# PSUM banks by age in place of a turn for each set, in a four-layer convolution and retention trunk on eight cores

## The edit

A group that is given a set now takes the bank of that set that was given away the longest time ago, whichever set it was given from; a bank that was never given away counts as oldest, and the lower number goes first. Fixed banks count as given away too. The 16 first modulation groups take theirs from `TAIL` in place of banks 0 to 4. Order and content of the work on every engine stay as they are.

```diff
@@ -71,20 +71,17 @@
         self.rewind()
 
     def rewind(self):
-        self.turn = {}
+        self.puts = 0
+        self.age = {}
         self.holder = {}
 
-    def take(self, key, lo, n):
-        i = self.turn.get((lo, n), 0)
-        self.turn[(lo, n)] = (i + 1) % n
-        return self.put(key, lo + i)
-
     def take_of(self, key, ring):
-        i = self.turn.get(ring, 0)
-        self.turn[ring] = (i + 1) % len(ring)
-        return self.put(key, ring[i])
+
+        return self.put(key, min(ring, key=lambda b: (self.age.get(b, 0), b)))
 
     def put(self, key, bank):
+        self.puts += 1
+        self.age[bank] = self.puts
         before = self.holder.get(bank)
         self.holder[bank] = key
         self.where[key] = bank
@@ -385,18 +382,15 @@
             q = Stream(e)
             todo = []
 
-            def claim(key, lo=0, n=5, at=None, ring=None):
-                if ring is not None:
-                    bank, before = banks.take_of(key, ring)
-                else:
-                    bank, before = banks.put(key, at) if at is not None else banks.take(key, lo, n)
+            def claim(key, at=None, ring=None):
+                bank, before = banks.take_of(key, ring) if at is None else banks.put(key, at)
                 for c in (act_done, dve_done):
                     if ("free", before) in c.table:
                         q.wait_ge(c, ("free", before))
                 return ps[bank]
 
             def mod_group(l, ot):
-                pm = claim(("mod", l, ot), ring=ALL if l == 2 and ot < 16 else CONV if l or ot >= 16 else None)
+                pm = claim(("mod", l, ot), ring=ALL if l == 2 and ot < 16 else CONV if l or ot >= 16 else TAIL)
                 if (l, ot // 16) == (0, 0):
                     q.wait_ge(ada0_in[ot % 8 // 2], "w")
                     w = ADA0[:, ot].rearrange("p (k m) -> p k m", k=8)
```

## What the kernel has to compute

```python
def conv_mixer(h, w_in, dw, dw_b, ln_g, ln_b, w_out):
    a, b, g = jnp.split(h @ w_in, 3, axis=-1)
    u = a * jax.nn.sigmoid(b)
    u = lax.conv_general_dilated(u, dw[:, None, :], ..., feature_group_count=D_INNER) + dw_b
    u = jax.nn.silu(layer_norm(u, ln_g, ln_b))
    return (u * jax.nn.silu(g)) @ w_out

# retention_mixer: q, k, v, g = split(h @ w_in); two chunked scans with per-head decays over
# chunks of 128 tokens, a norm per head, then (o * silu(g)) @ w_out and the final states

for i in range(DEPTH):                       # DEPTH = 4
    sh, sc, gt = adaln(cond, ada_w[i], ada_b[i])
    h = rms_norm(x, norm_g[i]) * (1.0 + sc) + sh
    x = x + gt * (conv_mixer(h, ...) if i % 2 == 0 else retention_mixer(h, ...))
y = rms_norm(x, final_norm_g)
```

## Where the time went without the edit

| what | value |
|---|---|
| time, median of 3 runs | 1764.35 us (1760.16 to 1766.06) |
| the profiled execution's own time | 1757.86 us |
| its span | 1756.3 us (slowest of 8 cores; 1744.8 to 1756.3) |
| TensorE matmuls, busy | 1598.7 us, 91% |
| VectorE, busy | 1024.7 us, 58% |
| ScalarE, busy | 838.5 us, 48% |
| GpSimd, busy | 169.4 us, 10% |
| chain that ended last, TensorE's share | 70% |
| matmuls of the output groups, line 503 | 140.9 us in 720 |
| mean granted TensorE clock of the core shown | 0.977 |

### Profiler output for the unedited kernel

The page is one execution under the profiler, slowest core; times in us unless marked ns, Lnnn a source line. Parts: engine busy times, 40 slices in busy tenths (PEclk is TensorE's granted clock), DMA queues, the critical chain, the costliest instruction groups (busy, mean ns, idle before and its releaser), DMA issues.

```text
span 1756.3 us, 29335 instructions; the slowest of 8 cores (1744.8 to 1756.3 us)
## 1 busy us (share of the span) xinstructions
PE 1598.7 (91%) x9496; PEld 851.6 (48%) x9496; DVE 1024.7 (58%) x1878; ACT 838.5 (48%) x1601; POOL 169.4 (10%) x285
## 2 busy tenths in 40 slices
PE   1799998998999999998978999999899999999885
PEld 0356665443544455444435666544355454444442
DVE  1456454793446566664866454559535566656576
ACT  1622223674446644456472222267634754464744
POOL 3001111110000000001301111011000000010000
PEclk9999999998999999999999999999999999999998
DMA  9567674556035451636814677547601626164133
GB/s 207 105 115 138 122 146 86 85 90 120 1 49 169 84 153 31 148 79 140 167 22 87 121 145 122 112 86 115 120 1 18 179 54 154 55 144 108 73 85 120
DMA packets 134596, 182.45 MB, mean 104 GB/s; under 512 B 16048, under 2 KB 63152, under 8 KB 133936
## 3 DMA queue, kind: packets, MB, share of 16 engines
q0 software_dynamic: 58656, 92.29, 34.1%
q1 hardware_dynamic: 75792, 88.28, 15.7%
HBM read 203.32 MB, written 47.19 MB: 143 GB/s over the span
## 4 chain that ended last, share of the span: by engine, by line
PE 70%; DVE 9%; DMA 7%; issue 5%; ACT 4%; SPq 4%; POOL 0%; DVEq 0%; ACTq 0%; POOLq 0%
PE ps L435 14%; PE ps L524 11%; PE ps L503 8%; PE ps L446 6%; PE ps L515 6%; PE ps L600 5%; DMA ADA<-rwout 3%; PE ps L575 3%; DVE TF L1104 3%; SPq L1434 2%; DMA XT<-xT 2%; DVE AR L1050 2%; PE ps L436 2%; PE ps L601 2%; PE ps L525 2%
## 5 line engine op out<-in xcount | busy, mean ns | idle before, releaser
L524 PE MATMUL ps<-WB,HT 128*128 128x512 bf16 x1120 | 272.5, 384 | 9.0 <-ACT AR L890 3.5
L435 PE MATMUL ps<-HT,WA 128*128 128x512 bf16 (+1 forms) x1260 | 262.3, 351 | 11.5 <-ACT HT L699 6.5
L1055 DVE SCALAR_TENSOR_TENSOR XT<-ps,MOD,XT 128x512 f32<-128x512 f32 (+1 forms) x240 | 151.3, 657 | 129.4 <-PE ps L505 79.5
L435 PEld LDWEIGHTS ps<-HT,WA 128*128 128x128 bf16 x1260 | 122.8, 99 | 120.8 <-issue 21.9
L524 PEld LDWEIGHTS ps<-WB,HT 128*128 128x128 bf16 x1120 | 109.3, 99 | 144.1 <-issue 20.0
L1010 DVE TENSOR_TENSOR WB<-ps,FST 128x512 bf16<-128x512 f32 (+1 forms) x96 | 57.6, 602 | 193.3 <-ACT FST L715 193.3
L446 PE MATMUL ps<-AR 128*128 128x320 bf16 x1024 | 163.5, 304 | 6.3 <-DMA AR<-WB 6.3
L996 DVE TENSOR_TENSOR AR<-ID,ARF 128x1152 bf16<-128x1152 bf16 x128 | 164.8, 1352 | 2.1 <-PE ps L448 0.5
L715 ACT ACTIVATE FST<-ps 128x512 f32<-128x512 f32 (+1 forms) x96 | 50.3, 525 | 225.4 <-PE ps L436 220.0
L503 PE MATMUL ps<-AR 128*128 128x512 bf16 (+1 forms) x720 | 140.9, 349 | 17.2 <-DVE AR L1050 9.2
L491 PE MATMUL ps<-HT,WA 128*128 128x512 bf16 (+1 forms) x672 | 136.3, 343 | 3.2 <-ACT TB L784 2.1
(11 more groups left out here) (194 smaller groups left out, 2627.9 us busy)
## 6 DMA issues: line engine op xcount, KB each, us to landing
st<-FST SPq DMA_DIRECT2D x160, 256.0 KB, 2.5
WA<-cwin POOLq DMA_DIRECT2D x92, 256.0 KB, 5.3
WB<-rwvg POOLq DMA_DIRECT2D x16, 1024.0 KB, 11.8
AR<-WB SPq DMA_DIRECT2D x256, 45.0 KB, 4.3
ADA<-adaw POOLq DMA_DIRECT2D x32, 256.0 KB, 5.5
FST<-adaw POOLq DMA_DIRECT2D x32, 256.0 KB, 5.8
AR<-cwout POOLq DMA_DIRECT2D x16, 512.0 KB, 6.5
WA<-rwqk POOLq DMA_DIRECT2D x32, 256.0 KB, 6.2
```

The source lines that it names most:

```text
L435: e.matmul(pa[:, :n], lhsT=w[:, kt, :], rhs=HT[:, kt, t0:t0 + n], start=(kt == 0), stop=False)
L524: e.matmul(pv[:], lhsT=HT[:, kt, t * 128:(t + 1) * 128], rhs=wv[:, kt, :], start=(kt == 0), stop=False)
L1055: e.scalar_tensor_tensor(out=XT[:, ft, t0:t0 + n], in0=pbank(key)[:, :n], scalar=MODS[l][:, 16 + ft, cond_of(bi):cond_of(bi) + 1], in1=XT[ ...
```

## Timing with the edit

New time over old: 0.9932, so faster.

With banks by age the kernel takes 1751.42 us (median of 5 runs, 1750.18 to 1756.06), against 1764.35 us for the kernel before, run again beside it (5 runs, 1760.16 to 1771.93). The ratio is 0.9932, 95% interval 0.9906 to 0.9958: faster by 0.7%, or 12 us.

The account below looks back on a forecast made before the run. The prediction took TensorE, 91% busy, to set the pace. 6.2 us in layer 0 and about 5.5 in layer 2 make 11.7, plus 1 elsewhere: 1764.35 - 12.7 = 1751.7, stated as 1752 us, between 1743 and 1761.

Parts of the forecast that it names:

- Main cause: Convolution layers, change from gate groups (seven banks) to output groups (six): largest gain, from layer 0 and 2 waits of 9.2 and 8.1 us.
- The step that the first output group starts about 8.4 us sooner: Layer 0, first output group: takes a bank of gate group 41 or 42, so starts near 395.0 us, not 403.41.
- The step that the early start then waits for the first square: Layer 0, first row-norm sum after four output groups: the early start is there at 409.5 us, the square ready near 413.3.
- That 6.2 us are kept in layer 0 and about 5.5 in layer 2: Output groups of layers 0 and 2: gain left after the wait for the first square, 11.7 us together.
- That the retention layers and the first modulation groups may add 1 us: Seams of the retention layers and first modulation groups: may add 1 us to the 11.7 us.
- The rival that the clock or the weight loads take all 12 us back and shifted banks add small waits behind residual adds: Clock or retention-layer weight loads cancel the gain, small waits behind residual adds: 1768 us; no chance of its own given.

## Review

### Why the forecast time held, though two of its terms did not

The forecast was 1752 us, the median 1751.42 us; but the sum came out by luck, through two errors that cancelled.

- **Main cause, as predicted in kind.** The gain comes from first output groups that follow a change of set of banks and had been given a bank filled one or two groups before, which had still to be emptied. Only three such groups count in the time, those of layers 0, 2 and 3. With just these three put back on the newest bank of the six, and everything else by age, the kernel took 1763.37 us, and the kernel before 1764.95 us beside it (ratio 0.9997, 0.9975 to 1.0019), where the change alone had brought 0.9932.
- **The step that the first output group starts about 8.4 us sooner: right.** In layer 0 the wait ahead of it fell from 9.2 us to 0.9 us on all eight cores, in layer 2 from 8.1 to 0.9. The profile had put the longer wait down to VectorE, whose multiplication at line 1050 ended 0.04 us before the matmul. What the group waited for was ScalarE's SiLU of gate group 47, 0.36 us earlier, in whose bank it was to write: with another bank and the same VectorE work the wait was gone. The Trainium skill, page "Perfetto Trace Analysis", section "Matmuls", asks that independent groups rotate through different PSUM banks, so that the emptying of one overlaps the next one's matmuls; the trace agrees (9.2 us of wait with the newest bank, 0.9 with the oldest), and shows that a rotation for each set breaks this where two sets meet.
- **The step that the early start then waits for the first square: right. That 6.2 us are kept in layer 0 and about 5.5 in layer 2: this is the step that failed.** Kept were 3.2 and 2.7 us. The forecast reckoned with a wait of 3.8 us for the first row-norm sum, whose square comes late because VectorE and ScalarE first make the decays of the next layer, and took every group behind that wait at full speed. The wait was 4.33 us, and behind it the granted clock averaged 0.56 for 6.4 us: the fifth output group took 5.97 us in place of 3.40. So the slow group that had followed the old wait was not saved but moved behind the new one. On the mean of the cores layer 0 won 8.2 us of wait and 1.9 of slow matmuls, and gave 7.0 back. A smaller part, some 0.7 us on the cores shown, was lost in reading: the forecast set the end of the new wait against the start of the fifth group before, with the sum's own 0.4 us left out, took that start from the chain, 0.16 us late, and had the square ready 0.2 us too soon. The Trainium skill, page "TensorE: Matmul & The Clock Gate", section "Part 1: The HAM clock gate", has TensorE at 1.2 GHz once it has been idle and at 2.4 GHz once it is busy; the trace agrees, with single matmuls of 0.63 us after the wait of 4.49 us in layer 3 and 0.38 us otherwise. With the first three sums moved behind the sixth output group, wait and slow group were both gone, each tail took 6.6 to 7.0 us less, and the kernel took 1740.44 us.
- **That the retention layers and the first modulation groups may add 1 us: mis-sized.** The stretch with the tail of layer 3 alone gave 5.4 us. Its first output group had been given the bank of the transposes issued just before it, and waited 4.49 us for ScalarE; this wait stood in the profile, but the forecast worked out bank numbers only for the convolution tails. There the clock was lost too (0.50 for the 5 us behind the wait). Here most of the gain was kept: the waits that came in its place were 0.43 and 0.86 us, and the clock stayed at 1.00 behind them. With that one tail changed the kernel took 1759.16 us against 1764.95 us (0.9964, 0.9944 to 0.9984). The tail of layer 1 won a wait as well (2.41 us, now 0.37) and gave all of it to a new one of 2.01 us: 32.6 us before, 32.7 after. The first modulation groups gave nothing: layer 0 reached the end of its gate groups at 389.5 us on average both times.
- **The rival that the clock or the weight loads take all 12 us back and shifted banks add small waits behind residual adds: not to that size.** Small waits did come, those just named in layers 1 and 3. The whole stretch of layer 1 was 1.3 us longer on average, less than it moved between two kernels that are the same there (423.8 and 427.7 us).

Together: 3.2 + 2.7 + 5.4 = 11.3 us, less 1.1 in the stretches between, is 10.2 us on the mean of eight cores in the two traces; the ratio of the slowest cores says 12 us, and its interval (0.9906 to 0.9958, some 7 to 17 us) holds both.

### What to carry to other kernels

Where sets of buffers overlap, a turn for each set is oldest-first only inside the set: write down, for the first group behind each change of set, who holds its buffer, how many groups ago it was given away, and when it will have been emptied. Here an age of one or two was a wait of 4.5 to 9.2 us, and one of five still one of 2.4. Then follow the early start to the next fixed order on the same engine (here a sum that needs another engine's first result), since a new wait there costs its own length and the slow matmuls that can follow it. A wait that the profile puts on one engine may be another's, so check each against the bank numbers, in every layer and not only in the largest.

### What the runs showed of the hardware

A stall of TensorE of 4.3 to 4.5 us was dearer than it looks: the matmuls behind it ran at a mean granted clock of 0.50 to 0.56 for 5 to 6.4 us, and one group of 16 lost 2.6 us on the core shown. The stall of 9.15 us in the kernel before was followed by much the same, 0.63 over 5.4 us and a loss of 2.0 us (5.37 - 3.40). The loss differs from core to core (1.3 to 2.9 us behind the stalls of 9.15 and 8.1 us, 1.5 to 3.1 behind those of 4.33 and 4.45), but on the mean of the eight it is 1.9 and 2.1 us behind the long stalls and 2.6 and 2.1 behind the short ones, so it hardly depended on which of the two lengths the stall had. It had not been expected that halving a stall would leave this part of its cost whole. Shorter waits did not act alike: the two of 0.43 and 0.86 us in layer 3 of the kernel after left the clock at 1.00, while the same wait of 2.0 us in layer 1 left it at 1.00 on core 5 (876.5 to 880) and was followed by 0.70 over 3 us on core 0 (870.5 to 873.5).
